# Multiplying the branches' first gate between the turns of the last pair's outputs

**Profiler page.** The page is one execution under the profiler, slowest core; times in us unless marked ns, Lnnn a source line. Parts: engine busy times, 40 slices in busy tenths (PEclk is TensorE's granted clock), DMA queues, the critical chain, the costliest instruction groups (busy, mean ns, idle before and its releaser), DMA issues.

```text
span 2109.8 us, 32708 instructions
## 1 busy us (share of the span) xinstructions
PE 1998.3 (95%) x12739; PEld 1729.6 (82%) x12739; DVE 1184.1 (56%) x1622; ACT 743.8 (35%) x840; POOL 238.1 (11%) x243
## 2 busy tenths in 40 slices
PE   5999999999999999999999996699999999999992
PEld 3798989888999999999999885577777777777772
DVE  4654545465554232232112656877777767777765
ACT  6622121221111111111111332455556555556552
POOL 1010101000000000000000113211121111121102
PEclk9999999999999999999999997799999999999997
DMA  9111112214444111112323748388888788888768
GB/s 312 37 51 46 42 43 73 79 41 143 138 140 128 43 38 50 40 40 67 95 90 115 270 148 308 112 321 321 321 308 310 263 309 320 320 312 317 265 252 311
DMA packets 179574, 365.97 MB, mean 173 GB/s; under 512 B 10564, under 2 KB 99596, under 8 KB 178628
## 3 DMA queue, kind: packets, MB, share of 16 engines
q1 hardware_dynamic: 162736, 311.23, 40.6%
q0 software_dynamic: 16688, 54.06, 8.4%
q10 hardware_dynamic: 100, 0.03, 0.0%
HBM read 322.26 MB, written 43.02 MB: 173 GB/s over the span
## 4 chain that ended last, share of the span: by engine, by line
PE 91%; DVE 4%; DMA 3%; SPq 1%; ACT 1%; issue 1%; DVEq 0%; ACTq 0%
PE ps L900 11%; PE ps L902 11%; PE ps L901 11%; PE ps L1163 8%; PE ps L1165 8%; PE ps L1172 8%; PE ps L1181 8%; PE ps L922 3%; PE ps L923 3%; PE ps L924 3%; PE ps L971 2%; PE ps L973 2%; PE ps L972 2%; PE ps L1081 2%; PE ps L1083 1%; PE ps L1082 1%
## 5 line engine op out<-in xcount | busy, mean ns | idle before, releaser
L2057 DVE TENSOR_TENSOR e_lo<-raw,e_hi 128x2048 fp32r<-128x2048 f32 x192 | 439.4, 2290 | 92.7 <-ACT e_hi L1533 92.7
L1533 ACT CAST e_hi<-raw 128x2048 fp32r<-128x2048 f32 x192 | 367.2, 1914 | 213.4 <-PE ps L1172 213.4
L900 PE MATMUL ps<-h_hi,w_hi 128*128 128x384 f32 x960 | 323.0, 336 | 1.9 <-DVE w_lo L1641 1.9
L901 PE MATMUL ps<-h_lo,w_hi 128*128 128x384 f32 x960 | 321.8, 335 | 0.0
L902 PE MATMUL ps<-h_hi,w_lo 128*128 128x384 f32 x960 | 321.8, 335 | 0.0
L1641 DVE TENSOR_TENSOR w_lo<-w_raw,w_hi 128x1024 fp32r<-128x1024 f32 x64 | 78.0, 1220 | 213.0 <-ACT w_hi L1278 212.9
L900 PEld LDWEIGHTS ps<-h_hi,w_hi 128*128 128x128 f32 x960 | 181.1, 189 | 8.9 <-issue 6.1
L901 PEld LDWEIGHTS ps<-h_lo,w_hi 128*128 128x128 f32 x960 | 181.2, 189 | 0.0
L902 PEld LDWEIGHTS ps<-h_hi,w_lo 128*128 128x128 f32 x960 | 181.0, 189 | 0.0
L1163 PE MATMUL ps<-e_hi,x_hi 128*128 128x512 f32 x512 | 159.6, 393 | 0.2 <-ACT x_hi L1539 0.2
L1165 PE MATMUL ps<-e_lo,x_hi 128*128 128x512 f32 x512 | 157.7, 389 | 0.0
(11 more groups left out here) (278 smaller groups left out, 3262.3 us busy)
## 6 DMA issues: line engine op xcount, KB each, us to landing
raw<-in_w_gate_dram SPq DMA_DIRECT2D x64, 1024.0 KB, 8.3
raw<-in_w_up_dram SPq DMA_DIRECT2D x64, 1024.0 KB, 13.5
raw<-in_w_down_dram SPq DMA_DIRECT2D x64, 1024.0 KB, 12.7
w_raw<-in_w_in_dram SPq DMA_DIRECT2D x48, 512.0 KB, 4.0
ada_k<-in_w_ada_dram SPq DMA_DIRECT2D x64, 256.0 KB, 2.7
merged_d<-merged POOLq DMA_DIRECT2D x16, 576.0 KB, 3.5
ada<-in_w_ada_dram SPq DMA_DIRECT2D x7, 1024.0 KB, 17.5
ret_part<-merged_d POOLq DMA_DIRECT2D x8, 576.0 KB, 4.0
```

The costliest lines, as they stand in the source:

```text
L900: pe.matmul(out, w_hi[:, slot, k, :], xh, start=(k == 0), stop=False)
L901: pe.matmul(out, w_hi[:, slot, k, :], xl, start=False, stop=False)
L1533: act.copy(e_hi[u % 4][:].rearrange("p k n -> p (k n)"), raw[(u + 8) % 12][:].rearrange("p k n -> p (k n)"))\
L2057: dve.tensor_tensor(e_lo[u % 4][:].rearrange("p k n -> p (k n)"), raw[(u + 8) % 12][:].rearrange("p k n -> p (k n)"), e_hi[u % 4][:].rearr ...
```

**Timings so far.**

| | before |
|---|---|
| time, median of 3 | 2111.87 us |
| the profiled execution's own time | 2111.6 us |
| its span in the profile | 2109.8 us |
| TensorE matmul busy | 1998.3 us (95%) |
| VectorE busy | 1184.1 us (56%) |
| ScalarE busy | 743.8 us (35%) |
| chain that ended last | PE 91%, DVE 4%, DMA 3% |
| TensorE matmuls between 300 and 560 us: idle before the transposes of `turn_outputs` (L996) | 3.4 us for zg L1792, 3.4 us for sm L1777, 1.5 us issue, 0.7 us for zg L1353 |

**Computes.**

```python
# D_MODEL = 1024; 128 context tokens and 1024 latent tokens, 8 retention heads of 128 values
proj = h @ w_in
q, k, v, g_ret, cb, cc, cx, ga, gb = jnp.split(proj, SPLIT_POINTS, axis=-1)
...
o, s_f, s_b = bidir_retention(q, k, v, lg_f, lg_b, s0_f, s0_b)
o = head_norm(o, gn_g)
y_ret = (jax.nn.silu(g_ret) * o) @ w_ret_o          # z = silu(g_ret) * o
y_conv = (cb * short_conv3(cc * cx, conv_w)) @ w_conv_o
merged = jax.nn.sigmoid(ga) * y_ret + jax.nn.sigmoid(gb) * y_conv
return merged @ w_o, s_f, s_b
```

**Patch.** TensorE: the last pair's `turn_outputs` calls are placed inside the product of the first branch gate, which loses its wait on `act_evicted` and gains waits for the PSUM banks. ScalarE: the split of that gate's weights moves behind the gate output 3, the split of the first y_ret's weights behind output 5, and z's high halves 0 to 3 between outputs 4 and 5. VectorE: the low half of the gate's weights moves ahead of `normalise(i, 3)`, z's low halves 0 and 1 ahead of `normalise(i, 4)`, and 2 and 3 and the low half of y_ret's weights between the `gate_outputs` calls.

```diff
 # TensorE
-            for g in range(N_G):
-                turn_outputs(PAIRS, g)
+            def first_ret_gate():
+                pe.wait_ge(w_lo_done, T_RETOUT + 1)
+                turns = {(0, 4): (0, 1), (1, 0): (2, 3), (1, 4): (4,)}
+                for b in range(NB):
+                    for k in range(KD):
+                        for g in turns.get((b, k), ()):
+                            turn_outputs(PAIRS, g)
+                        if k == 0:
+                            if b < 2:
+                                pe.wait_ge(gates_out, UNITS * PAIRS - 3 + b)
+                            else:
+                                pe.wait_ge(normed, N_G * PAIRS)
+                        out = ps[:, b, 0:CB]
+                        xh, xl = h_hi[:, k, b * CB:(b + 1) * CB], h_lo[:, k, b * CB:(b + 1) * CB]
+                        pe.matmul(out, w_hi[:, 0, k, :], xh, start=(k == 0), stop=False)
+                        pe.matmul(out, w_hi[:, 0, k, :], xl, start=False, stop=False)
+                        mm = pe.matmul(out, w_lo[:, 0, k, :], xh, start=False, stop=(k == KD - 1))
+                mm.then_inc(projected, 1)
 
             def ret_out(n):
-                pe.wait_ge(act_evicted, EA_RETOUT + n)
-                project(T_RETOUT + 2 * n, 0, h_hi, h_lo)
+                if isinstance(n, int):
+                    first_ret_gate()
+                else:
+                    pe.wait_ge(act_evicted, EA_RETOUT + n)
+                    project(T_RETOUT + 2 * n, 0, h_hi, h_lo)
                 pe.wait_ge(gated, N_G * PAIRS)
...
 # ScalarE
+                    if last and n == 3:
+                        split(T_RETOUT, 2, 0, 0)
+                    if last and n == 4:
+                        act.wait_ge(o_made, N_G * PAIRS)
+                        act.wait_ge(z_in, 16)
+                        for k in range(4):
+                            high_z(k)
                 if last:
-                    split(T_RETOUT, 2, 0, 0)
+                    split(T_RETOUT, 2, 0, 1)
...
-            act.wait_ge(o_made, N_G * PAIRS)
-            act.wait_ge(z_in, 16)
-            for k in range(KD):
-                if k == 4:
-                    act.wait_ge(on_turned, N_G * PAIRS)
+            act.wait_ge(on_turned, N_G * PAIRS)
+            for k in range(4, KD):
                 if k == KD - 2:
                     act.wait_ge(gated, N_G * PAIRS)
-                act.copy(z_hi[:, k, :], ...).then_inc(z_hi_done, 1)
+                high_z(k)
...
 # VectorE
                 if not last:
                     split_panel(i + 1, 3)
+                else:
+                    split(T_RETOUT, 2, 0, 0)
                 normalise(i, 3)
                 measure(i, 4)
                 if last:
-                    split(T_RETOUT, 2, 0, 0)
+                    low_z(0)
+                    low_z(1)
                 normalise(i, 4)
...
-            for g in range(N_G):
-                gate_outputs(PAIRS, g)
-            dve.wait_ge(gated, N_G * PAIRS)
-            for k in range(KD):
-                dve.wait_ge(z_hi_done, k + 1)
-                dve.tensor_tensor(z_lo[:, k, :], ..., ALU.subtract).then_inc(z_lo_done, 1)
+            low_z(2)
+            gate_outputs(PAIRS, 0)
+            gate_outputs(PAIRS, 1)
+            low_z(3)
+            gate_outputs(PAIRS, 2)
+            gate_outputs(PAIRS, 3)
+            split(T_RETOUT, 2, 0, 1)
+            gate_outputs(PAIRS, 4)
+            for k in range(4, KD):
+                if k == KD - 2:
+                    dve.wait_ge(gated, N_G * PAIRS)
+                low_z(k)
```

More of the change, by code:

```diff
@@ L1353, in out_of_gates, with high_z @@
                 act.activation(zg[:, c_, b * CB:(b + 1) * CB], ps[:, GATE_BANK[n], 0:CB], ACT.Silu).then_inc(gates_out, 1)
+            def high_z(k):
+                act.copy(z_hi[:, k, :], z_ret[:, k, :] if k < KD - 2 else zg[:, k - KD + 2, :]).then_inc(z_hi_done, 1)
             def pair(i, last=False):
@@ L1385, in _ @@
             pair(PAIRS - 1, last=True)
-            act.wait_ge(o_made, N_G * PAIRS)
-            act.wait_ge(z_in, 16)
-            for k in range(KD):
-                if k == 4:
-                    act.wait_ge(on_turned, N_G * PAIRS)
+            act.wait_ge(on_turned, N_G * PAIRS)
+            for k in range(4, KD):
                 if k == KD - 2:
                     act.wait_ge(gated, N_G * PAIRS)
-                act.copy(z_hi[:, k, :], z_ret[:, k, :] if k < KD - 2 else zg[:, k - KD + 2, :]).then_inc(z_hi_done, 1)
+                high_z(k)
             act.wait_ge(z_lo_done, KD)
             def ret_gate(n):
-                split(T_RETOUT, 2, n, 1)
+                if not isinstance(n, int):
+                    split(T_RETOUT, 2, n, 1)
                 act.wait_ge(dve_evicted, ED_RETOUT + n)
@@ L1840, in pair, with low_z @@
                 if last:
-                    split(T_RETOUT, 2, 0, 0)
+                    low_z(0)
+                    low_z(1)
                 normalise(i, 4)
+            def low_z(k):
+                dve.wait_ge(z_hi_done, k + 1)
+                dve.tensor_tensor(z_lo[:, k, :], z_ret[:, k, :] if k < KD - 2 else zg[:, k - KD + 2, :], z_hi[:, k, :].bitcast(F32),
+                                  ALU.subtract).then_inc(z_lo_done, 1)
             PER = (NT - 1) * 3 + 1 + (NT - 2) + (NT - 2) + 2 * NT + 2 * (2 * NT - N_G) + 2 * N_G
@@ L1848, in _ @@
             pair(PAIRS - 1, last=True)
-            for g in range(N_G):
-                gate_outputs(PAIRS, g)
-            dve.wait_ge(gated, N_G * PAIRS)
-            for k in range(KD):
-                dve.wait_ge(z_hi_done, k + 1)
-                dve.tensor_tensor(z_lo[:, k, :], z_ret[:, k, :] if k < KD - 2 else zg[:, k - KD + 2, :], z_hi[:, k, :].bitcast(F32),
-                                  ALU.subtract).then_inc(z_lo_done, 1)
+            low_z(2)
[10 more added lines that the diff above has]
+                low_z(k)
             def banks(t):
```

**Forecast.** Behind the last pair, TensorE's pause and VectorE's chain to the second gate were taken to limit, not TensorE's work. Of gains of 6.5 and 6 us the smaller was taken off whole: 2105.9 us, range 2103.6 to 2109.0.

**After the run.** The kernel needs nearly the same time, 0.33% less.

The changed kernel took 2106.66 us (median of 9, 2105.78 to 2109.48); the kernel before, run beside it, 2114.40 us (median of 9, 2110.12 to 2117.11). The ratio is 0.9967 with a 95% interval of 0.9959 to 0.9975: 7.0 us less by the ratio, 5.3 to 8.7 by its interval.

What follows compares the result with a forecast made beforehand.

Steps and rivals of the forecast that it cites:

- TensorE, said to need 15 us for the gate and the turns: Behind the last gate block: 12.4 us for 72 matmuls plus 2.5 for 20 transposes, so y_ret may start 6.5 us sooner.
- That no transpose would wait: Inside the first branch gate: VectorE's gating should be just ahead of each transpose, a condition of the 6.5 us gain.
- VectorE, said to end z's low halves at about 455.2 us: Behind the last pair: moved halves and splits let the modulation sum start 6 us before its 461.24 us.
- The cost of a low half of z: On VectorE ahead of the modulation sum: each low half of z costs 1.28 us; four of them move.
- the smaller of the two gains: VectorE's 6 us against TensorE's 6.5: the second gate waits for VectorE's chain, so the 6 us counts.
- That everything behind is only shifted: Everything behind the change in the kernel keeps its length, so 6 us come off the whole time.
- the clock lost at the second wait: In TensorE's later wait, for the second gate: it costs as much clock as before, so no gain or loss.
- The sum of 6 us: Whole kernel: 6 us taken off, giving 2105.9 us; faster by over 0.2% was given 0.74.
- The feared way to a slower time: In the first gate: moved halves stall VectorE's queue, a transpose holds matmuls, clock halves: about 2118 us; slower given 0.04.

**Why the prediction was right.**

Main cause: VectorE's chain. In the changed kernel the low halves of z and of two weights stand further ahead in VectorE's program, where most of their time falls into waits that it had. So the modulation sum behind them starts 6.0 us sooner behind the last gate block (21.7 to 15.7 us), and with it the weight load queued behind the sum's loads, and the second gate, which came 5.3 us sooner (40.3 to 35.0). Three kernels show it, each measured against the kernel before. With z's halves and those of y_ret's weights put back, and the gate still multiplied between the transposes of the last pair's outputs (the turns), there was no gain (ratio 1.0002, 0.9993 to 1.0011). With 5.54 us of additions whose result is not used put between z's halves and the sum, there was none either (0.9998, 0.9988 to 1.0007). With the halves early and all turns ahead of the gate, as before the change, 4.9 us of gain were left (0.9977, 0.9968 to 0.9986).

- TensorE, said to need 15 us for the gate and the turns instead of 21.7, and so to start y_ret 6.5 us sooner (its own numbers give 6.7): right. The gate's first matmul started at 439.85 us and y_ret at 455.09, 15.2 us later; counted from the last gate block, y_ret came 6.6 us sooner. That no transpose would wait was nearly so: two waits, 0.19 and 0.16 us.
- VectorE, said to end z's low halves at about 455.2 us, with no working given, and to start the sum 6 us sooner: the sizes were right, 455.50 and 455.42 us, the latter against 461.24. The way there was right in part. From the normalising of the last pair's third group to the sum VectorE waited 7.5 us before and 2.1 after. Gone are a wait of 4.07 us for the high half of the gate's weights and three of 0.49, 0.42 and 1.12 us. The waits for GpSimd's root did not take in moved work: where the low half of the gate's weights (1.19 us) was put in front, the wait went from 1.41 to 1.19 us, and two low halves of z (2.6 us) left 0.91. GpSimd's first step of the root took 0.20 us without VectorE's moved work beside it, 1.09 with the weights' low half and 1.22 with z's, and its second step 1.01 and, with z's, 2.00. With z's halves put back, the last two steps took 0.20 and 1.01 again. The chain that led to the second gate now runs through these steps, and the 2.1 us are still waited there; no run tried to take them out.
- The cost of a low half of z, said to be 1.28 us: right, 1.27 to 1.28 from start to start, and 1.35 for one alone. The Trainium skill, "VectorE: DVE Perf Modes", in the section on the TRN2 errata, gives (N + 151) / 0.96 ns for a float32 addition of two tensors, by which 1152 elements are an estimate of 1357 ns. The four unused additions of that width took 1357 to 1361 ns each, so the trace agrees.
- That the smaller of the two gains is the one that counts: right, and shown by the two kernels that each do one half. Filling TensorE's pause alone was worth nothing, since it came back as one wait of 7.53 us for y_ret's weights, which stood behind z's halves. Behind early halves the filling is worth the 2.5 us between 2109.19 and 2106.73 us: with all turns ahead of the gate TensorE, not VectorE, is last at the second gate (37.8 us behind the last gate block against 34.8).
- That everything behind is only shifted: right to within the spread. From the last of the eight modulation sums to the end the trace read 1440.1 us before and 1440.8 after, and 1443.1 in a second trace of the changed kernel.
- That the clock lost at the second wait would be what it was: this step missed, it is not a fixed term. Before, the granted clock was 0.50 (1.2 of 2.4 GHz) from 481 to 484 us, behind waits of 1.76 and 1.89 us:

```profile
481.00:483.00 2.00, 2.00 (x8) 2.00 (x7) 2.00 (x4) 0.00 (x0) 1.08 (x2) 0.50 0.23 94
```

  Of two executions of the changed kernel with nearly the same first wait (2.88 and 2.98 us), one had 0.50 from about 471.2 to 478.1 us and the other 1.00 throughout; the last matmul of the eight sums came 224.8 and 223.0 us behind the last gate block. With all turns ahead of the gate and the halves early TensorE had no wait there and the clock stayed at 1.00; the sums ended 4.1 us sooner than before although the second gate came only 2.5 sooner. The Trainium skill, "TensorE: Matmul & The Clock Gate", Part 1, says of a kernel's start that the same kernel can show different numbers of slow matmuls from run to run. These two traces show such a difference in the middle of a kernel, worth 1.8 us.
- The sum of 6 us against 7.0 measured (5.3 to 8.7): the size was right within the interval. That 2105.9 us lies so near to 2106.66 has some luck in it. The prediction started from 2111.87 us, the median of three executions; the median of nine was 2114.40, 2.5 us more, and this and the smaller gain offset each other. The two profiled executions alone would have said 4.5 us. The one of the kernel before, at 2111.6 us, was among its faster ones, and its times go with the granted clock: of 29 executions of the kernel before, the fastest (2110.04 us) had a mean granted clock of 0.979 and the eight slowest (2115.5 to 2117.15) 0.974 to 0.976, while all fifteen of the changed kernel had 0.976 to 0.979. In which pauses the others lost it stays open, as only one execution of the kernel before was traced.
- The feared way to a slower time, a stalled transpose that holds the gate and halves its clock, did not happen: the clock was 1.00 from 440 to 471 us.

**What to carry to other kernels.**

Before you fill a pause of the busiest engine, follow the chain of waits past the pause to the next common wait, and see whether that comes sooner too. Here filling it alone was worth nothing. Program order in a queue ties together work that shares no data: here a weight load stood behind the loads of a sum, and the sum behind z's halves, so moving the halves ahead gave 4.9 us with TensorE's pause still open. A wait is not free room by itself: moved work can slow the very engine that is waited for, as it slowed GpSimd here. To show which of two moved chains counts, do each alone; gains of such pairs need not add (here 4.9 and 0 apart gave 7.4 together).

**What the runs showed of the hardware.**

Nearly the same wait cost clock in one execution and none in the next. With 2.88 us idle, four narrow matmuls and 1.02 us idle, 0.50 was granted from the narrow matmuls on; with 2.98 and 1.84 us idle, 1.00. The narrow matmuls took 3.00 us in the one and the second gate's first row 0.69 us, against 1.88 and 0.44 us in the other. So one trace of each kernel can misstate a change in a pause by about 2 us, and the repeated times are the better measure.

A small step of GpSimd (128x4 elements) that took 0.20 us in the kernel before took 1.09 us while VectorE subtracted two 128x1024 tensors and 1.22 us while it subtracted two of 128x1152; the next step took 2.00 us instead of 1.01 beside the second of those. The four traces that have z's halves there agree within 0.01 us, and in the kernel with these put back the steps took 0.20 and 1.01.
